# Summing the squares of the out projection on VectorE instead of on TensorE

## The edit

VectorE keeps a tile `total` of 128 x 512 in SBUF. It copies the first square into it and adds each later one behind the residual sum of the next tile. TensorE multiplies `total` by the matrix of ones once, behind its last transposes. `summed` is now counted up by VectorE, and ScalarE's Ln waits for `mean_done`.

```diff
+        total = sb("total", [P, T])
...
-            act.wait_ge(summed, KT + 2)
+            act.wait_ge(mean_done, 1)
...
-            def sum_squares(n, slot, start=False, stop=False):
-                pe.wait_ge(squared, n + 1)
-                nc.tensor.matmul(mean[:], const["ones"], square[:, slot], start=start, stop=stop,
-                                 skip_group_check=True).then_inc(summed, 1)
-
             project(0, 0)
             project(1, 1)
-            sum_squares(0, 0, start=True)
             turn(0, 0)
             for i in range(1, KT // 2):
                 for s in range(2):
                     project(2 * i + s, s)
-                    sum_squares(2 * i + (s - 1), 1 - s)
                     turn(2 * i + (s - 1), 1 - s)
-            sum_squares(KT - 1, 1, stop=True)
             turn(KT - 1, 1)
+            pe.wait_ge(summed, KT + 2)
+            nc.tensor.matmul(mean[:], const["ones"], total[:], start=True, stop=True).then_inc(mean_done, 1)
 
         @block.vector
         def _(dve):
...
+            def add_square(n, s):
+                dve.wait_ge(squared, n + 1)
+                dve.wait_ge(summed, n + 2)
+                nc.vector.tensor_tensor(total[:], total[:], square[:, s], ALU.add).then_inc(summed, 1)
+
+            add(0, 0)
+            add(1, 1)
+            dve.wait_ge(squared, 1)
+            nc.vector.tensor_copy(total[:], square[:, 0]).then_inc(summed, 1)
+            with dve.Fori(1, KT // 2) as i:
                 for s in range(2):
...
+                    add(2 * i + s, s)
+                    add_square(2 * i + (s - 1), 1 - s)
+            add_square(KT - 1, 1)
```

More of the change, by code:

```diff
@@ L1381, in out_stage @@
         square = sb("square", [P, 2, T])
+        total = sb("total", [P, T])
         mean = ctx.enter_context(nc.psum_tensor("out_mean", [P, T], F32))
-        squared, summed, logged = sem("squared"), sem("summed"), sem("logged")
+        squared, summed, mean_done, logged = sem("squared"), sem("summed"), sem("mean_done"), sem("logged")
         ps_turn = [ctx.enter_context(nc.psum_tensor(f"out_turn{i}", [P, NC, P], F32)) for i in range(2)]
@@ L1454, in _ @@
         def _(pe):
-            nc.tensor.nop().then_inc(summed, 2)
             def turn(n, slot):
@@ L1488, in _, with add @@
             nc.vector.nop().then_inc(added, 2)
+            nc.vector.nop().then_inc(summed, 2)
             dve.wait_ge(x_landed, 16)
-            with dve.Fori(0, KT // 2) as i:
+            def add(n, s):
+                dve.wait_ge(ring.used, ring.base + n + 3)
+                x = x_mid[:, ds(n, 1)].rearrange("p a t -> p (a t)")
+                nc.vector.tensor_tensor(x, x, acc[s][:], ALU.add).then_inc(added, 1)
+            def add_square(n, s):
[7 more added lines that the diff above has]
+            with dve.Fori(1, KT // 2) as i:
                 for s in range(2):
-                    dve.wait_ge(ring.used, ring.base + 2 * i + (s + 3))
-                    x = x_mid[:, ds(2 * i + s, 1)].rearrange("p a t -> p (a t)")
-                    nc.vector.tensor_tensor(x, x, acc[s][:], ALU.add).then_inc(added, 1)
+                    add(2 * i + s, s)
+                    add_square(2 * i + (s - 1), 1 - s)
+            add_square(KT - 1, 1)
     ring.base += KT
```

## What the kernel has to compute

```python
def _rms(x32):
    return x32 * lax.rsqrt(jnp.mean(jnp.square(x32), axis=-1, keepdims=True) + NORM_EPS)
...
    return mix @ w_out            # end of mixing_block
...
        x = x + mixing_block(h, ...)
        h = rmsnorm(x, norm_ffn_w[layer])
        x = x + peer_ffn(h, ...)
```

## The kernel as it stood

| | before |
|---|---|
| device time, median of 3 | 5006.86 us (5006.20 to 5008.29) |
| profiled execution | 5005.71 us, span 5003.9 us |
| TensorE busy | 4865.2 us, 97% of the span |
| VectorE busy | 3167.1 us, 63% |
| ScalarE busy | 1689.4 us, 34% |
| GpSimd busy | 1059.0 us, 21% |
| mean granted TensorE clock | 0.987 |
| `out_mean` matmuls, all 16 tiles | 32, median 591 ns each |
| `out_acc` matmuls, all 16 tiles | 768, median 387 to 389 ns each |

### One profiled run, no edit

How to read it: one execution, slowest core, us unless ns; L and a number is a source line. 1 busy time by engine, 2 the same in 40 slices (tenths; PEclk the granted TensorE clock), 3 DMA queues, 4 the chain that set the end, 5 groups by cost and what they waited for, 6 DMA issues and landing times. The chain is left out here.

```text
span 5003.9 us, 65592 instructions
## 1 busy us (share of the span) xinstructions
PE 4865.2 (97%) x24160; PEld 4199.5 (84%) x24160; DVE 3167.1 (63%) x4253; ACT 1689.4 (34%) x1740; POOL 1059.0 (21%) x425
## 2 busy tenths in 40 slices
PE   8999969999999999999989999999999899999998
PEld 6777758888887787887879999999999788888887
DVE  5666658878888100101038866666767599888888
ACT  3223223333333322222232348875222222222221
POOL 2333310000000344443334430001322011111110
PEclk9999989999999999999999999999999999999999
DMA  3222212222221333334323357778998799888885
GB/s 123 80 84 88 80 59 87 80 80 80 82 80 65 128 113 113 141 126 166 114 92 116 113 213 281 277 279 305 336 341 327 278 338 319 307 305 308 299 300 204
DMA packets 238757, 913.95 MB, mean 183 GB/s; under 512 B 18400, under 2 KB 109152, under 8 KB 160608
## 3 DMA queue, kind: packets, MB, share of 16 engines
q1 hardware_dynamic: 201824, 644.63, 36.6%
q0 software_dynamic: 36864, 268.45, 14.7%
HBM read 837.78 MB, written 75.24 MB: 182 GB/s over the span
## 5 line engine op out<-in xcount | busy, mean ns | idle before, releaser
L195 POOL TENSOR_TENSOR ring_low<-ring_raw,ring_high 128x2048 fp32r<-128x2048 f32 x165 | 767.5, 4652 | 2181.9 <-ACT ring_high L190 2181.9
L213 PE MATMUL rt_acc<-h_high,ring_high 128*128 128x384 f32 (+1 forms) x2304 | 792.1, 344 | 15.0 <-DVE h_low L231 12.3
L214 PE MATMUL rt_acc<-h_low,ring_high 128*128 128x384 f32 (+1 forms) x2304 | 785.7, 341 | 0.0
L215 PE MATMUL rt_acc<-h_high,ring_low 128*128 128x384 f32 (+1 forms) x2304 | 785.4, 341 | 0.0
L190 ACT ACTIVATE ring_high<-ring_raw 128x2048 fp32r<-128x2048 f32 x336 | 643.6, 1916 | 380.5 <-PE out_acc L215 127.8
L213 PEld LDWEIGHTS rt_acc<-h_high,ring_high 128*128 128x128 f32 x2304 | 433.6, 188 | 30.2 <-issue 9.8
L215 PEld LDWEIGHTS rt_acc<-h_high,ring_low 128*128 128x128 f32 x2304 | 433.4, 188 | 10.5
L214 PEld LDWEIGHTS rt_acc<-h_low,ring_high 128*128 128x128 f32 x2304 | 433.6, 188 | 9.3
L213 PE MATMUL hg_acc<-h_high,ring_high 128*128 128x512 f32 x1024 | 408.3, 399 | 9.6 <-DVEq L1025 9.6
L215 PE MATMUL hg_acc<-h_high,ring_low 128*128 128x512 f32 x1024 | 401.1, 392 | 0.0
L214 PE MATMUL hg_acc<-h_low,ring_high 128*128 128x512 f32 x1024 | 399.7, 390 | 0.0
(11 more groups left out here) (319 smaller groups left out, 9950.6 us busy)
## 6 DMA issues: line engine op xcount, KB each, us to landing
ring_raw<-u_tiles SPq DMA_DIRECT2D x128, 1024.0 KB, 5.5
ring_raw<-v_tiles SPq DMA_DIRECT2D x128, 1024.0 KB, 6.6
ring_raw<-w_hg SPq DMA_DIRECT2D x64, 1024.0 KB, 4.8
ring_raw<-w_ssd SPq DMA_DIRECT2D x48, 1024.0 KB, 4.7
ring_raw<-w_mix_s SPq DMA_DIRECT2D x32, 1024.0 KB, 4.8
ring_raw<-w_mix_h SPq DMA_DIRECT2D x32, 1024.0 KB, 4.8
gelu<-sb_rt_gelu SPq DMA_DIRECT2D x128, 192.0 KB, 5.1
gates<-gate_table SPq DMA_DIRECT2D x12, 2048.0 KB, 7.7
```

The costliest lines, as they stand in the source:

```text
L195: nc.gpsimd.tensor_tensor(ring.low[:, slot], ring.raw[:, slot], ring.high[:, slot].bitcast(F32), ALU.subtract).then_inc(ring.low_ready, 1)
L213: nc.tensor.matmul(out, high[:, m], x_high[:, k, tokens], start=(k == 0), stop=False, skip_group_check=True)
L214: nc.tensor.matmul(out, high[:, m], x_low[:, k, tokens], start=False, stop=False, skip_group_check=True)
L215: last = nc.tensor.matmul(out, low[:, m], x_high[:, k, tokens], start=False, stop=(k == KT - 1), skip_group_check=True)
```

## Measured

The kernel needs nearly the same time, 0.21% less.

| | before | after |
|---|---|---|
| device time, median of 19 each | 5006.20 us | 4995.77 us |
| range of the runs | 5003.39 to 5008.84 us | 4991.26 to 5000.51 us |
| profiled execution | 5005.71 us, span 5003.9 us | 4995.77 us, span 4994.0 us |
| mean granted TensorE clock | 0.987 | 0.987 |

The ratio is 0.9979 with a 95% interval of 0.9972 to 0.9987. The kernel is faster by 10.4 us or 0.21%. That it is faster is clear. Whether by more than 0.2% is not: the interval runs from 0.13% to 0.28%.

What follows compares the result with a forecast made beforehand. The prediction took TensorE to bound the out stage: 5006.9 us, less 12.0 us for 14 sums leaving TensorE, plus 0.7 us for an addition at the end, gave 4995.6 us, with a range of 4993.0 to 4999.0 us.

Steps and rivals of the forecast that it cites:

- What bounds the stage: Out stage: TensorE is the limit, busy for all 50 us at clock 1.00, so 16 more VectorE operations are hidden.
- What the sum cost on TensorE: Between products of the out stage: each sum of squares holds TensorE 0.86 us; 14 leave, making 12.0 us.
- What the end gave back: End of the out stage: VectorE's addition of the last square precedes the one matmul and adds 0.7 us.
- From Ln to the next stage: Behind the out stage's Ln: everything up to the next stage hangs on Ln and moves by that 0.7 us.
- The later stages: Stages behind the out stage: they should move as a whole; no separate size given.
- The clock: Products of the out stage: denser order granted 0.88, not 1.00, costs 24 us, about 5019 us; chance given as little.
- The chance: Whole kernel: faster by more than 0.2% (bound 4996.8 us) 0.75, within it 0.22, slower 0.03.

## Review

### Why the prediction was right

The forecast was 4995.6 us; 4995.77 us was measured, inside the range of 4993 to 4999 us. That the two lie within 0.2 us is luck. The forecast was a gain of 11.3 us from 5006.9 us, the median of three runs; the gain was 10.4 us from 5006.2 us, the median of 19. The scatter of the kernel (9 us from the fastest to the slowest run after) is larger than either difference. What the traces confirm is the sum of the terms:

- **What bounds the stage.** The forecast took TensorE as the limit, since it was busy for all of a 50 us window at a granted clock of 1.00 while VectorE worked 2.75 us. Shown: with 56 more additions on VectorE (69.6 us of busy time) the stage stayed at 170.1 us from its first residual sum to its last; with one float32 matmul put back behind each of 14 products it went from 170.0 to 181.9 us.
- **What the sum cost on TensorE.** This is the main cause of the measured gain. The forecast read 0.86 us from the distance between the starts of the sum and of the transposes behind it, and not from the 590 ns beside each row, and counted 14 of the 16 sums, those that stood ahead of a product: 12.0 us. The traces show 11.85 us. With only the matmul put back in these 14 places, the kernel took 5007.19 us, the time of the kernel before (5006.64 us on that chip), though it had no wait for ScalarE's square between its products. With a float32r matmul of the same shape there, the type of the products, it took 4999.76 us. The Trainium skill, FP8 and Floating Point Precision, section TensorE Precision Notes, says that true float32 takes four passes through the array. The trace agrees roughly: 0.85 us against 0.23 us, a factor of 3.7.
- **What the end gave back.** The forecast put 0.7 us on the addition of the last square that now precedes the matmul, from the 0.69 us of a residual sum of the same size. Measured: 0.73 us (3.30 us against 2.57 us from the last residual sum to Ln), and with the last square left to TensorE it was 2.57 us again. The addition of the last but one square was hidden behind ScalarE's square, as forecast, but by 0.05 us only (it ends at 2541.58, the square at 2541.63).
- **From Ln to the next stage.** Here the forecast missed. It let everything up to the next stage move with Ln; but from Ln to the first VectorE instruction of the next stage it takes 7.18 us in the kernel before and 6.76 to 6.79 us in all five others, also in the one that leaves the last square to TensorE. It is 0.4 us, and the forecast had nothing for it. ScalarE starts the next stage 6.19 to 6.21 us behind Ln in all six, so it is VectorE alone that came later before. VectorE's program ended with its loop before and has instructions behind the loop in the others; whether that is the reason was not tried, and the cause stays open.
- **The later stages.** The forecast let them move as a whole. The next stage's first VectorE instruction came 10.8 us earlier and the end of the span 9.9 us earlier; the 0.9 us between is less than the scatter of a kernel.
- **The clock.** The way to a slower kernel, a granted clock of 0.88 in place of 1.00 with the denser order, did not happen: it was 1.00 in a window of 100 us inside the stage and 0.987 over the span, as before. The 0.88 was assumed; from 2400 to 2535 us all six kernels show 1.00. Where the clock did differ in this stage, in its first product (0.62 over 6 us before, 0.50 after), the two kernels are the same, and it cost this one trace 0.6 us.
- **The chance.** "Faster by more than 0.2%" was given 0.75. The measured 0.21% lies on that bound, and its interval from 0.13% to 0.28% doesn't say on which side. Only 0.4 us lie between the gain of 10.4 us and the bound.

### What to carry to other kernels

When TensorE is busy without a gap, read the price of a small matmul from the start of it to the start of what follows it, and multiply it by the number of places where something the end depends on stands behind it. A sum over partitions is linear, so idle VectorE can add the tiles first and TensorE sums once; the price is one addition on the path at the end, which an arrangement like the one tried here (the total early, the last tile by itself) avoids. That was read from its trace; in the device time 0.73 us can't be told from scatter. A plain float32 matmul of 128x512 cost nearly four times a float32r one here (0.85 us against 0.23 us), so look for it first in such a stage.

### What the runs showed that was not expected

An addition on VectorE with both inputs in SBUF waited until a GpSimd instruction under way had ended, whenever the two met. In the kernel that leaves the last square to TensorE, one addition was free to run later than the others and met GpSimd's split, the subtraction that makes the low part of a weight tile (timeline):

```profile
2530.37 0.69 DVE L1499 TENSOR_TENSOR sb_out_total<-sb_out_total,sb_out_square 128x512 f32<-128x512 f32 x1
...
2531.77 4.61 POOL L195 TENSOR_TENSOR ring_low<-ring_raw,ring_high 128x2048 fp32r<-128x2048 f32 x1 [6.77 <-ACT ring_high L190]
...
2532.24 4.68 DVE L1499 TENSOR_TENSOR sb_out_total<-sb_out_total,sb_out_square 128x512 f32<-128x512 f32 x1 [1.18 <-ACT sb_out_square L1425]
```

The same addition takes 0.69 us at 2530.37 and 4.68 us at 2532.24, where it started 0.47 us behind a split that runs until 2536.38; it ends at 2536.92, 0.54 us after the split. In the kernel with 56 more additions on VectorE the longest took 5.12 us. It goes the other way round as well: one split of that kernel started at 2395.48, 0.01 us behind an addition of 0.69 us, and took 5.15 us in place of 4.61. The Trainium skill, SBUF — State Buffer, sections Who interferes with whom and Summary: rules for kernel authors, says that a VectorE instruction with two SBUF inputs contends with a GpSimd instruction that reads SBUF, and that the second one to issue is blocked until the first finishes. The traces agree.

The changed kernel has the same pair of instructions and pays nothing. The additions of its loop come right behind the residual sum and end before the split starts:

```profile
2461.33 0.68 DVE L1493 TENSOR_TENSOR sb_out_total<-sb_out_total,sb_out_square 128x512 f32<-128x512 f32 x1
2462.43 0.62 ACT L1425 ACTIVATE sb_out_square<-x_mid_front 128x512 f32 x1
2462.61 4.61 POOL L195 TENSOR_TENSOR ring_low<-ring_raw,ring_high 128x2048 fp32r<-128x2048 f32 x1 [6.74 <-ACT ring_high L190]
```

The margin is 0.6 us (2462.01 to 2462.61), and all 15 additions took 683 to 691 ns. The forecast took 0.7 us for an addition from one that reads PSUM and did not weigh this meeting; that none was blocked was luck. Even a blocked one would have been hidden inside the stage, as the 56 more additions show, but not at its end, where the last addition is on the path; there GpSimd has nothing left to split (its last split starts at 2530.79 and takes 4.61 us, the last addition starts at 2541.7).
